# Ordering TensorE's score and output products of a chunk by how they divide the array, in a hybrid decoder step

### What does this kernel compute?

```
S_t = diag(a_t) S_{t-1} + k_t v_t^T ;  o_t = S_t^T q_t
```

```
att = where(causal, q_in k_in^T, 0)
o   = q_in S + att v
S   = exp(b_last) S + (k exp(b_last - b))^T v
```

### What was edited?

The heads are sorted into two lists, `A_PLACES` (bank, place in the bank, head; the four heads of A, alternating between the banks, and so between the lower and the upper 64 partitions) and `B_PLACES` (the four of B, bank 0 first). The scores become three loops over both lists: all L1748 products, A then B; all 32-column products, A with a = 0, A with a = 64, then B the same way; all 64-column products, A then B. Both signals `att_pe` come in the last of these runs, after the second and the fourth head of B. The two waits for the masks of the chunk before become one for both, ahead of the scores. In the outputs the eight state products come first, A then B, and the eight value products behind them, bank by bank. Only the first of them in each bank starts an accumulation group, and only the last ends it. The waits for the squares become one ahead of the state products; the wait for each bank's mask stands now ahead of that bank's value products. The count of products, their operands and their results' places are unchanged, and no other engine's program is touched.

```diff
+A_PLACES = [(g, at, ORDER[4 * g + at]) for at in (0, 1) for g in (0, 1)]
+B_PLACES = [(g, at, ORDER[4 * g + at]) for g in (0, 1) for at in (2, 3)]
...
                     pe.wait_ge(prep_done, C + 1)
-                    for g in range(2):
-                        if C >= 1:
-                            pe.wait_ge(att_dve, 2 * (C - 1) + g + 1)
-                        for at, n in enumerate(ORDER[4 * g:4 * g + 4]):
+                    if C >= 1:
+                        pe.wait_ge(att_dve, 2 * C)
+                    for heads in (A_PLACES, B_PLACES):
+                        for g, at, n in heads:
                             slot, lo, kw = head_place(n)
                             r, o = slice(lo, lo + kw), at * SC
                             nc.tensor.matmul(ps[:, g, o:o + SC], k_in[j][r, slot, :], q_in[j][r, slot, :],
                                              start=True, stop=True)
-                            for a in (0, 64):
+                    for heads in (A_PLACES, B_PLACES):
+                        for a in (0, 64):
+                            for g, at, n in heads:
+                                slot, lo, kw = head_place(n)
+                                r, o = slice(lo, lo + kw), at * SC
                                 nc.tensor.matmul(ps[a:a + 32, g, o + a + 32:o + a + 64], k_out[j][r, slot, a:a + 32],
                                                  q_in[j][r, slot, a + 32:a + 64], start=True, stop=True)
+                    for heads in (A_PLACES, B_PLACES):
+                        for m, (g, at, n) in enumerate(heads):
+                            slot, lo, kw = head_place(n)
+                            r, o = slice(lo, lo + kw), at * SC
                             last = nc.tensor.matmul(ps[0:64, g, o + 64:o + SC], k_64[j][r, slot, :],
                                                     q_64[j][r, slot, :], start=True, stop=True)
-                        last.then_inc(att_pe, 1)
+                            if heads is B_PLACES and m % 2 == 1:
+                                last.then_inc(att_pe, 1)
...
                     if C == 0:
                         pe.wait_ge(zero_state, 1)
+                    if C >= 1:
+                        pe.wait_ge(osq_act, 2 * C)
+                    for g, at, n in A_PLACES + B_PLACES:
+                        slot, lo, kw = head_place(n)
+                        nc.tensor.matmul(ps[:, 6 + g, at * SC:(at + 1) * SC], state[lo:lo + kw, slot, :],
+                                         q_st[j][lo:lo + kw, slot, :], start=(at == 0), stop=False)
                     for g in range(2):
                         pe.wait_ge(att_dve, 2 * C + g + 1)
-                        if C >= 1:
-                            pe.wait_ge(osq_act, 2 * (C - 1) + g + 1)
                         for at, n in enumerate(ORDER[4 * g:4 * g + 4]):
-                            slot, lo, kw = head_place(n)
-                            o = ps[:, 6 + g, at * SC:(at + 1) * SC]
-                            nc.tensor.matmul(o, state[lo:lo + kw, slot, :], q_st[j][lo:lo + kw, slot, :],
-                                             start=True, stop=False)
-                            last = nc.tensor.matmul(o, val[:, c, n * V:(n + 1) * V], att[:, g, at, :],
-                                                    start=False, stop=True)
+                            last = nc.tensor.matmul(ps[:, 6 + g, at * SC:(at + 1) * SC], val[:, c, n * V:(n + 1) * V],
+                                                    att[:, g, at, :], start=False, stop=(at == 3))
                         last.then_inc(o_pe, 1)
```

### What does the profiler show before the change?

How to read it: one execution, slowest core, us unless ns; L and a number is a source line. 1 busy time by engine, 2 the same in 40 slices (tenths; PEclk the granted TensorE clock), 3 DMA queues, 4 the chain that set the end, 5 groups by cost and what they waited for, 6 DMA issues and landing times.

```text
span 1480.2 us, 21856 instructions
## 1 busy us (share of the span) xinstructions
PE 1458.5 (99%) x9390; PEld 1361.1 (92%) x9390; DVE 629.2 (43%) x963; ACT 361.6 (24%) x520; POOL 104.6 (7%) x123
## 2 busy tenths in 40 slices
PE   7999999999999999999999999999999999999997
PEld 7999987899999997799999999999999898989896
DVE  5322357546322356565343433334342525252526
ACT  5222534431221443455101010101010111111114
POOL 0000433200000063200000000000000000000000
PEclk9999988879999996899999999999999999999999
DMA  4621201225222210022101111110101010101003
GB/s 173 171 85 60 86 29 58 70 69 177 86 85 89 85 58 29 1 97 72 58 29 57 32 54 56 51 61 29 57 28 57 28 57 28 57 28 57 28 1 121
DMA packets 28114, 94.54 MB, mean 64 GB/s; under 512 B 2176, under 2 KB 15648, under 8 KB 19232
## 3 DMA queue, kind: packets, MB, share of 16 engines
q1 hardware_dynamic: 28064, 93.81, 18.0%
HBM read 85.81 MB, written 8.00 MB: 63 GB/s over the span
## 4 chain that ended last, share of the span: by engine, by line
PE 96%; DVE 2%; ACT 1%; issue 1%; POOL 0%; DMA 0%; DVEq 0%; SPq 0%; ACTq 0%; POOLq 0%
PE ps L1532 26%; PE ps L1533 26%; PE ps L1534 26%; PE ps L1748 2%; PE ps L1763 2%; PE ps L1791 1%; PE ps L1789 1%; PE ps L1753 1%; PE ps L1720 1%; PE ps L1751 1%; PE ps L1849 1%; PE ps L1822 1%; PE ps L1539 1%; PE ps L1540 1%; PE ps L1570 1%
## 5 line engine op out<-in xcount | busy, mean ns | idle before, releaser
L1532 PE MATMUL ps<-f_hi,whi 128*128 128x384 f32 (+1 forms) x1056 | 347.9, 329 | 0.6 <-DVE f_lo L1067 0.6
L1533 PE MATMUL ps<-f_lo,whi 128*128 128x384 f32 (+1 forms) x1056 | 347.7, 329 | 0.0
L1534 PE MATMUL ps<-f_hi,wlo 128*128 128x384 f32 (+1 forms) x1056 | 347.6, 329 | 0.0
L1457 DVE TENSOR_TENSOR gated<-gated,ps 128x384 f32<-128x384 f32 (+1 forms) x66 | 35.1, 532 | 402.7 <-ACT gated L953 402.7
L1532 PEld LDWEIGHTS ps<-f_hi,whi 128*128 128x128 f32 x1056 | 198.4, 188 | 1.1 <-issue 0.8
L1533 PEld LDWEIGHTS ps<-f_lo,whi 128*128 128x128 f32 x1056 | 198.4, 188 | 0.5
L1534 PEld LDWEIGHTS ps<-f_hi,wlo 128*128 128x128 f32 x1056 | 198.4, 188 | 0.0
L953 ACT ACTIVATE gated<-ps 128x384 f32<-128x384 f32 (+1 forms) x66 | 31.3, 474 | 667.9 <-PE ps L1534 667.9
L1532 PE MATMUL ps<-h_hi,whi 128*128 128x256 f32 (+1 forms) x624 | 180.2, 289 | 0.5 <-DVE h_lo L1067 0.4
L1534 PE MATMUL ps<-h_hi,wlo 128*128 128x256 f32 (+1 forms) x624 | 179.8, 288 | 0.0
L1533 PE MATMUL ps<-h_lo,whi 128*128 128x256 f32 (+1 forms) x624 | 179.7, 288 | 0.0
(11 more groups left out here) (270 smaller groups left out, 2164.4 us busy)
## 6 DMA issues: line engine op xcount, KB each, us to landing
raw<-in_wstream_f SPq DMA_DIRECT2D x33, 1024.0 KB, 4.8
raw<-in_wstream_a SPq DMA_DIRECT2D x19, 1024.0 KB, 4.8
raw<-in_wstream_b SPq DMA_DIRECT2D x16, 1024.0 KB, 4.7
x_res<-in_x_prompt SPq DMA_DIRECT2D x12, 512.0 KB, 5.7
out_y_prompt<-x_res SPq DMA_DIRECT2D x7, 512.0 KB, 2.6
x_res<-in_state_hgrn SPq DMA_DIRECT2D x4, 512.0 KB, 8.7
val<-in_x_prompt SPq DMA_DIRECT2D x4, 512.0 KB, 5.4
out_new_hgrn_s<-x_res SPq DMA_DIRECT2D x4, 512.0 KB, 4.7
```

The source lines that it names most:

```text
L1457: nc.vector.tensor_tensor(gated[:, s, 0:w], gated[:, s, 0:w], ps[:, 2 * s + 1, 0:w], ALU.mult).then_inc(gm_done, 1)
L1532: nc.tensor.matmul(out, a_hi, b_hi, start=first, stop=False)
L1533: nc.tensor.matmul(out, a_hi, b_lo, start=False, stop=False)
L1534: return nc.tensor.matmul(out, a_lo, b_hi, start=False, stop=last)
```

### How long did it take before?

| what | us |
|---|---|
| median of 3 runs | 1487.27 |
| lowest and highest run | 1478.19, 1488.52 |
| span of the profiled execution, first to last instruction | 1480.2 |
| PE busy in it | 1458.5 (99%) |
| DVE, ACT, POOL busy | 629.2, 361.6, 104.6 |
| mean granted clock of PE | 0.969 |

### Did it help?

Run time went down by 3.3%.

| | before | after |
|---|---|---|
| median, us | 1482.73 (4 runs, 1478.16 to 1488.52) | 1433.35 (4 runs, 1433.11 to 1438.22) |
| span of the profiled execution | 1480.2 | 1430.9 |
| its mean granted clock | 0.969 | 0.988 |

The ratio is 0.967, 95% interval 0.963 to 0.971: faster by 49.4 us, where 40 were forecast. The forecast of 1447 (1447.3 before rounding) was 13.9 too high: 9.4 from the gain, and 4.5 from the base, since one more run of before moved its median from 1487.3 to 1482.7. What lies around the span is 2.2 us (1433.11 - 1430.9), not the 7.1 that I had put there.

The account below looks back on a forecast made before the run. PE, busy 99% of the span, was taken as the bound. Chunk gains summed to 43.3 us, less 3 in each half for the clock, plus 3 for halves: gain 40, 1487.3 - 40 = 1447 us, range 1430 to 1464.

Parts of the forecast that it names:

- The price of a switch: Scores and outputs: each change of array division costs PE 0.16 to 0.19 us; switches fall from 24 to 6 and 8 to 2.
- Halves: Scores and outputs of A: upper and lower row halves side by side save 0 to 1.3 us a chunk; 3 booked.
- the sum: Scores of a chunk at full clock: streams 1.76, 0.88 and 0.88 plus six switches 0.96, 4.5 us against 6.9.
- slower rival: Narrow passes in long runs can't hide weight loads on the same strip, 0.16 us each; 1498 us, chance 0.03.
- First chunks: Chunks 0 and 4: 10.2 us with a wait for k_st, plus 1.6 for low clock, 11.8; gains 5.6 and 8.7.
- Last chunks: Last chunk of each half: 12.6 + 1.5 of sample scores, and 12.6, against 20.14 and 19.02; gains 6.0 and 6.4.
- Middle chunks: Two middle chunks of each half: 28.6 us, PE waiting 0.85 and 2.45 for kT copies; gains 9.1 and 7.5.
- The clock: Chunks: mean clock above 0.9, staying up in the scores; 3 us a half taken off for waits, between 0 and 9.
- clock stays down: Chunks: the clock stays down about as now, scores fall only to 8.3 us; gain near 29, 1458 us, chance 0.20.
- PE never waits: Chunks: middle ones also take PE's 12.6 us; gain 53.6, 1434 us, 1425 with halves, chance 0.14.
- Halves cost a switch: A runs in scores and outputs: alternating halves cost 2.7 us a chunk, about 15 given back; 1462 us, chance 0.10.
- nothing moves: Scores and outputs: the switches aren't what costs, so the time stays at 1487 us; chance 0.03.

Follow-up runs that it names:

- E6: The changed kernel with the 128-column scores taken from A and B heads in turn again; 1442.9 us, ratio 0.973 to before.
- E10: The changed kernel with all A heads reading and using one 64-row half in scores and state products; 1442.9 us, ratio 0.973 to before.
- E1: The kernel before with only the scores in the new order, outputs as before; 1440.7 us, ratio 0.976 to before.
- E2: The kernel before with only the outputs changed (order and flags), scores as before; 1467.3 us, ratio 0.993 to before.
- E7: The changed kernel with scans and a weight unit's low part moved out of DVE's middle chunks; 1422.1 us, ratio 0.959 to before.
- E9: The kernel before with only the outputs' accumulation flags changed, one group a bank; 1482.8 us, ratio 1.003 to before.
- E3: The changed kernel with A_PLACES sorted by bank, so both heads of one half of the rows come first; 1435.0 us, ratio 0.972 to before.
- E4: The changed kernel with ACT's kT copies ahead of the next chunk's exps for c = 1 and 2; 1433.4 us, ratio 0.970 to before.
- E5: The changed kernel with the strips of the 32-column products innermost again; 1437.0 us, ratio 0.973 to before.

### Why was the prediction right, and where it was off?

**The price of a switch** (0.16 to 0.19) held for the 128-column products: E6 gives 0.195, and sorting took 18 of 24 out of the scores and 6 of 8 out of the outputs. Among narrow products it was priced somewhat high, as the point on narrow runs shows.

**Halves** was the mis-sized term. I put it between 0 and 1.3 us a chunk and took a third, 3 us in all. E10 measures 1.32 a chunk, 10.6 in eight, of which 7.2 reach the stretches of chunks. The upper end was the true one for PE's own work: my sum over the streams was right, and I discounted it too much for waits that exist only in the middle chunks.

**Narrow runs.** Without halves the scores take 4.19 us (E10), against 4.5 in the sum. On one half and one strip, E10's 32-column passes start every 0.032 us and its 64-column ones every 0.058, so the slower rival is refuted. Where such a run goes over from 64 to 128 rows, the gap between the starts of its last pass and the next run's first, and the one behind it, exceed that spacing by 0.11 us together at 32 columns and 0.14 at 64, but 0.19 at 128: the 0.16 that the sum gave each of its six switches was too much for the narrow ones, and no other run isolates them.

**First chunks**: 9.3 us each against 11.8. The reserve of 1.6 for the low clock was not needed (1.00 in the windows), and the scores were 1.2 shorter. The next transposes do wait for k_st (0.66 and 0.68), as forecast, which is why the outputs' shorter time brings nothing there. Of the stretches this was the one furthest off, 5.05 us in two chunks.

**Last chunks**: 12.43 and 11.47 against 14.1 and 12.6, 2.85 in all, of which 2.6 are halves.

**Middle chunks**: 30.7 and 30.4 against 28.6, or 31.6 with the 3 us a half for the clock. Here the timeline of DVE bears the forecast out term by term, C = 1 to C = 2, from T = 219.70:

```profile
219.98 1.63 DVE L1167 SCALAR_TENSOR_TENSOR state<-state,fac,ps 128x128 f32<-128x128 f32 x6
...
227.50 0.93 DVE L1123 TENSOR_TENSOR q_in<-q_in,p_main 128x768 f32<-128x768 f32 x1
...
232.45 1.97 DVE L1154 TENSOR_TENSOR p_main<-p_main 128x512 f32<-128x512 f32 x1
...
234.95 1.63 DVE L1167 SCALAR_TENSOR_TENSOR state<-state,fac,ps 128x128 f32<-128x128 f32 x6
236.50 2.57 DVE L1293 TENSOR_TENSOR_SCAN b_main<-con,b_main 128x768 f32<-128x768 f32 x1
```

Masks over at T+7.8 (forecast 7.8), update at T+15.25 (15.35), scan begun at T+16.8 (16.9). Only the scan's end was missed: T+19.3 instead of 18.6, as it took 2.57 us instead of 1.75. PE's kT products began at T+21.9 (forecast 21.2) and, after a wait of 4.64, ran at the low clock: 2.92 us where those of C = 1 took 1.58, the sums 2.4 instead of 1.8. The step that failed is thus the length of the waits, 11.2 in all against 6.6: most of it is PE arriving sooner (its scores of C = 1 end 0.9 us earlier than forecast, those of C = 2 1.5), and 0.7 is the scan.

**The clock.** The forecast was a mean above 0.9 over the chunks; the windows give 0.94, with four of six stretches at 1.00. With two levels the low one held for 2 x (1 - mean) of a stretch: 64.7 us before, 13.4 after. An estimate from the two head times of the earlier trace rows (1.37 and 0.86, 37% lost): the low level cost 24 us of the chunks before and 5 after. So some 19 of the 47 us are the clock's by this estimate. They came with the sorting of the scores (E1 against E2); that it was the gaps of the switches in them, and not another trait of the old order, is argued and not shown. No run fixed the clock, so this share is not shown by itself either. It fits the rest roughly: 24 switches fewer in a chunk, at 0.175, are 34 us, halves 10.6, the clock 19, less 12.5 of new waits, or 51 against the 47.3 measured. The rival "clock stays down" is refuted.

"PE never waits" was right on what PE alone needs: 1425 with halves from the old base (1420 from the new; with the full 1.3 us a chunk 1423 and 1419), and E7, which removes nearly all the new waits, is at 1422. But it takes that further change. "Halves cost a switch" and "nothing moves" are refuted by E10 and by the result.

The account: forecast 43.3 before the clock and the halves, measured 47.3 (first chunks +5.05, middle -3.9, last +2.85), and 2 us more outside the chunks, of which 1.6 in the sample's part, 21.6 instead of 23.2 us (262.81 to 284.36 after). Those 1.6 are hardly the change's: E9, with before's order, has 21.7 us there, and the granted clock is 0.61 in before, 0.65 in E9 and 0.66 in after. That the total came out within a quarter of the forecast gain is in part cancellation: the halves were booked 7.6 us too small and the first chunks' clock reserve of 3.2 was not needed, while the waits turned out 4.6 longer.

### What carries over to other kernels?

Where small products with different divisions of the array alternate, count the switches and sort them: here 0.16 to 0.20 us each between wide products, less between narrow ones. With 24 of them in the scores of a chunk the clock fell in the scores of every chunk, with six in none, which by estimate added half as much again to what the switches themselves took. Products on different halves of the rows ran side by side wherever they stood in a run of four, so price them at the full overlap on stretches where PE is the bound. After such a gain look at once for the next engine's chain: 11 more us were to be had by moving work of DVE's that wasn't needed in those chunks.

### What did the runs show that was not expected?

**PE takes products out of turn.** E3's four passes of one half don't hold up the other half's four behind them. So the sentence that every queue runs in order, in the description of the kernel before, is too strong for PE. The Trainium skill (TensorE: Matmul & The Clock Gate, Part 3) says that matmuls start and end strictly in program order; E3's run of 1.74 us, against 2.14 in E10, isn't reconciled with that. The same part's rule that I weighed in the prediction, that a load overlaps only across row groups, is contradicted in long runs too: E10's passes on one half follow every 0.11 us, each with a load of its own hidden beside the pass before.

**POOL slows DVE's scan.** The scan L1293 took 2.57 us when it began inside POOL's gate (235.10 to 237.45), and 1.74 with POOL idle:

```profile
221.53 1.74 DVE L1293 TENSOR_TENSOR_SCAN b_main<-con,b_main 128x768 f32<-128x768 f32 x1
```

```profile
235.10 2.35 POOL L471 TENSOR_TENSOR p_main<-p_main 128x1024 f32<-128x1024 f32 x1 [1.23 <-DVE p_main L1154]
```

The excess is 0.83 us, the overlap 0.95. The Trainium skill (SBUF — State Buffer, Who interferes with whom) says that a DVE instruction with two SBUF inputs contends with a GpSimd instruction that reads SBUF, and that the ports they share are an exclusive lock; this agrees. The faster PE brought the two together: before, the same scan began after the gate's end and took 1.75.

**The low clock moves.** It stands behind waits of PE (C = 2, 5 and 6 of after, C = 3 of E4) and in the sample's part of every kernel, and runs of one kernel differ: after's lie near 1433 or at 1438, E5's at 1432 or 1437. The times follow the mean clock: among the twelve runs of before beside E5 the shortest, 1471.5 us, has 0.977 and the longest, 1490.9, has 0.963. What fixes the spread is open: the four runs of E7 lie within 0.5 us, but so do those of E6, which has more of the low clock.
